# Two first units side by side in four stages, and the first tile's rest on DVE

## The edit

`Dense` has the parameter `abreast`. With 2, its PE stream takes the first two units in turn, the second one three steps behind the first: steps 0, 1, 2 of unit 0, then step 3 of unit 0 and step 0 of unit 1, and so on, until step 7 of unit 0 and step 4 of unit 1, and then steps 5, 6, 7 of unit 1. The change sets it in four stages. In `Scaled`, the `lo` of tile 0 moves from POOL to DVE, behind the scaling of tile 1, under a semaphore of its own (`lo_first`).

```diff
--- before.py
+++ after.py
@@ -958,12 +958,18 @@
     def __init__(self, sem, sbuf, source, gain, scale, halves, T):
         self.source, self.gain, self.scale, self.halves, self.T = source, gain, scale, halves, T
         self.scaled, self.hi_done, self.lo_even, self.lo_odd = sem("scaled"), sem("hi_done"), sem("lo_even"), sem("lo_odd")
+        self.lo_first = sem("lo_first")
         self.full = sbuf("full", [P, 4, T])
         self.slots = KT + 1
         self.weights = [1] * self.slots
 
     def ready(self, eng, t):
-        eng.wait_ge(self.lo_even if t % 2 == 0 else self.lo_odd, t // 2 + 1)
+        if t == 0:
+            eng.wait_ge(self.lo_first, 1)
+        elif t % 2 == 0:
+            eng.wait_ge(self.lo_even, t // 2)
+        else:
+            eng.wait_ge(self.lo_odd, t // 2 + 1)
 
     def rest(self, eng, t):
         eng.wait_ge(self.hi_done, t + 1)
@@ -983,13 +989,15 @@
 
                     self.ready(dve, t - 4)
                 dve.scalar_tensor_tensor(self.full[:, t % 4, :], self.source(t), self.gain(t), self.scale, ALU.mult, ALU.mult).then_inc(self.scaled, 1)
+            if t == 1:
+                self.rest(dve, 0).then_inc(self.lo_first, 1)
             if t >= 2 and t % 2 == 0:
                 self.rest(dve, t - 1).then_inc(self.lo_odd, 1)
             yield
 
     def pool(self, pool):
         for t in range(KT):
-            if t % 2 == 0:
+            if t >= 2 and t % 2 == 0:
                 self.rest(pool, t).then_inc(self.lo_even, 1)
             yield
         yield
@@ -2741,7 +2749,7 @@
                     units += feature_units(ws, 2 + i, h, n, w, act=tile(qm, i))
                 for i in range(IX_K + 1):
                     units += feature_units(ws, 4 + SP_Q + i, h, n, w, act=tile(early, i))
-                dense = Dense(sem, psum, ws, units, 5 + SP_Q + IX_K)
+                dense = Dense(sem, psum, ws, units, 5 + SP_Q + IX_K, abreast=2)
                 run.lanes([1] * scaled.slots + [0] * dense.slots, [dense, scaled])
             with phase(nc, run) as (sem, sbuf, psum):
                 units = feature_units(ws, 0, h, n, w, act=tile(fm, SP_K))
@@ -2841,7 +2849,7 @@
                 dense.wait_unit(act, n * t + 1)
 
             units = [unit for i in range(KT) for unit in feature_units(ws, i, lambda t: out.tile(t, T_OUT), N2, W_OUT, dve=add(i), ready=ready if i == 0 else None)]
-            dense = Dense(sem, psum, ws, units, KT)
+            dense = Dense(sem, psum, ws, units, KT, abreast=2)
             scaled = Norm(sem, sbuf, k, A, tiles_of(b.x, N2, W_OUT, OUT), T_OUT, N2, W_OUT, tile_done, merged.acc[:, 0, 0, :], merged.acc[:, 0, 1:3, :],
                           b.scale[:, 0:T_OUT],
                           cut=(lambda t: k.vec[:, ffn + t:ffn + t + 1], halves),
@@ -3507,7 +3515,7 @@
                 for p in range(TM3 // (2 * P)):
                     units += token_units(ws, 13 + 2 * p, h, S, values(2 * p * P))
                 units += features(19, FF, lambda i: tile(fox, i))
-                dense = Dense(sem, psum, ws, units, 18 + FOX_TILES)
+                dense = Dense(sem, psum, ws, units, 18 + FOX_TILES, abreast=2)
 
                 def gate_ready(dve):
                     for unit in range(4):
```

## What the kernel has to compute

```python
def second_block(x, ...):                      # third_block: the same order, other mixers
    h = concat([meta_tokens (16 rows), x (512 rows)])
    h = h + _mixer(_rmsnorm(h, attn_norm), w_in, ..., w_out)    # 528 x 1024 into many projections
    h = h + _conv_ffn(_rmsnorm(h, ffn_norm), w_up, ..., w_down)

# third block
    h = rmsnorm_3(x, norm_mix_g)               # 512 x 1024
    z = h @ w_in                               # its first product waits for h
    ...
    merged = (gates[:, :, 0] * (ya @ wb[:o_a])
              + gates[:, :, 1] * (yb @ wb[o_a:o_b])
              + gates[:, :, 2] * (yc @ wb[o_b:]))
    x = x + merged @ w_out                     # its first product waits for merged
    h2 = rmsnorm_3(x, norm_ffn_g)
    ...
```

## Where the time went without the edit

| quantity | value |
|---|---|
| time, median of 3 runs | 3054.43 us (3048.85 to 3057.22) |
| the profiled execution's own time | 3050.57 us |
| its span in the profile | 3048.6 us |
| its mean granted TensorE clock | 0.976 of full |
| PE busy | 2892.5 us (95%), 16265 matmuls |
| DVE, ACT, POOL busy | 1343.4, 1138.3, 1237.0 us (44%, 37%, 41%) |
| `lo` of one tile in `Scaled` (L970), POOL, 8 of them, min/median/max | 1657/1744/1827 ns |
| `lo` of one tile in `Scaled` (L970), DVE, 8 of them, min/median/max | 678/851/1695 ns |
| first `lo` of the second and of the third block starts at | 1093.3 and 2146.0 us |

### One profiled run, no edit

The page is one execution under the profiler, slowest core; times in us unless marked ns, Lnnn a source line. Parts: engine busy times, 40 slices in busy tenths (PEclk is TensorE's granted clock), DMA queues, the critical chain, the costliest instruction groups (busy, mean ns, idle before and its releaser), DMA issues. The chain is left out here.

```text
span 3048.6 us, 40438 instructions
## 1 busy us (share of the span) xinstructions
PE 2892.5 (95%) x16265; PEld 2360.5 (77%) x16265; DVE 1343.4 (44%) x2446; ACT 1138.3 (37%) x2067; POOL 1237.0 (41%) x595
## 2 busy tenths in 40 slices
PE   6999989999999979999998999999899999999998
PEld 4875558888988867677787989988787666778887
DVE  5237650341133233673542556532476542556620
ACT  4347662222244323443553422222343455422221
POOL 5432224454344432221222545554445423545553
PEclk9999999999999988999998999999999999999999
DMA  7310003222322211113223322233222223422332
GB/s 261 138 49 15 15 28 97 97 97 97 118 90 97 97 42 54 42 42 99 64 84 102 135 83 97 90 100 107 80 91 83 81 74 120 139 83 97 97 104 90
DMA packets 83458, 272.71 MB, mean 89 GB/s; under 512 B 9863, under 2 KB 10119, under 8 KB 83144
## 3 DMA queue, kind: packets, MB, share of 16 engines
q1 hardware_dynamic: 81936, 269.23, 26.6%
q10 hardware_dynamic: 1336, 0.89, 0.1%
HBM read 255.34 MB, written 14.75 MB: 89 GB/s over the span
## 5 line engine op out<-in xcount | busy, mean ns | idle before, releaser
L131 POOL TENSOR_TENSOR weights_lo<-weights_raw,weights_hi 128x1024 fp32r<-128x1024 f32 x415 | 1006.5, 2427 | 1350.2 <-ACT weights_hi L123 1350.0
L123 ACT ACTIVATE weights_hi<-weights_raw 128x1024 fp32r<-128x1024 f32 x415 | 437.6, 1058 | 1061.4 <-PE acc L473 598.2
L471 PE MATMUL acc<-h_hi,weights_hi 128*128 128x512 f32 (+2 forms) x1832 | 673.3, 368 | 29.3 <-POOL h_lo L1338 7.9
L472 PE MATMUL acc<-h_lo,weights_hi 128*128 128x512 f32 (+2 forms) x1832 | 647.5, 353 | 0.0
L473 PE MATMUL acc<-h_hi,weights_lo 128*128 128x512 f32 (+2 forms) x1832 | 647.3, 353 | 0.0
L471 PEld LDWEIGHTS acc<-h_hi,weights_hi 128*128 128x128 f32 x1832 | 350.8, 191 | 109.2 <-issue 55.4
L473 PEld LDWEIGHTS acc<-h_hi,weights_lo 128*128 128x128 f32 x1832 | 350.8, 192 | 45.9
L472 PEld LDWEIGHTS acc<-h_lo,weights_hi 128*128 128x128 f32 x1832 | 351.7, 192 | 42.2 <-issue 0.2
L471 PE MATMUL gate_acc<-h_hi,weights_hi 128*128 128x258 f32 (+1 forms) x528 | 169.5, 321 | 1.7 <-DVEq L191 1.7
L472 PE MATMUL gate_acc<-h_lo,weights_hi 128*128 128x258 f32 (+1 forms) x528 | 169.3, 321 | 0.0
L473 PE MATMUL gate_acc<-h_hi,weights_lo 128*128 128x258 f32 (+1 forms) x528 | 168.8, 320 | 0.0
(11 more groups left out here) (418 smaller groups left out, 5116.7 us busy)
## 6 DMA issues: line engine op xcount, KB each, us to landing
weights_raw<-in_stream SPq DMA_DIRECT2D x415, 512.0 KB, 3.5
weight_ring<-in_w_ada SPq DMA_DIRECT2D x24, 512.5 KB, 7.8
gates<-gate_tiles SPq DMA_DIRECT2D x24, 258.0 KB, 4.3
gate<-gates SPq DMA_DIRECT2D x8, 774.0 KB, 5.6
gates<-gate_tiles SPq DMA_DIRECT2D x24, 256.0 KB, 4.2
held<-gates SPq DMA_DIRECT2D x8, 768.0 KB, 5.2
flipped<-bias_rows SPq DMA_DIRECT2D x8, 320.0 KB, 4.4
x<-in_x SPq DMA_DIRECT2D x2, 1024.0 KB, 14.2
```

The lines of the kernel that those rows point to most:

```text
L123: act.activation(self.hi[:, at % CUT, :], self.raw[:, at % RAW, :], ACT.Copy).then_inc(self.hi_done, 1)
L131: pool.tensor_tensor(self.lo[:, at % CUT, :], self.raw[:, at % RAW, :], self.hi[:, at % CUT, :].bitcast(F32), ALU.subtract).then_inc(self. ...
L471: pe.matmul(out, left[0], right[0], start=start, stop=False)
L472: pe.matmul(out, left[0], right[1], start=False, stop=False)
```

## On the chip

Change in run time: -0.42%.

The changed kernel took 3040.76 us (median of 5 runs, 3034.26 to 3043.61), the kernel before 3054.43 us (also of 5, 3048.85 to 3057.22). The ratio, worked out from the runs and not from the two medians, is 0.9958 with a 95% interval of 0.9944 to 0.9971, which is 12.8 us faster (8.9 to 17.1 us).

A forecast was written before the change was run, and what follows sets the result against it. The tensor engine was taken as the bound once its inputs are there. Gains of 2.3, 1.2, 1.3 and 0.6 us, 5.4 us together, plus 1 us for the moved rest and clock made 6.4 us: 3048 us, range 3042 to 3054.

The forecast's parts named there:

- 1.2 us for the third block's start: Third block's start: tensor engine waits of 7.0 us less 5.8 us for the first tile leave 1.2 us to gain.
- 0.6 us for its projection: Third block's projection: the tensor engine waits 0.6 us for its last tile, all of it to be gained.
- It stays, since the stages behind are full of matmuls: After the four changed stages: the 6.4 us gained in all is kept to the end of the kernel.
- What can be filled is small: Four stages: fillable waits between tiles are 2.7 and 1.2 us at the starts, 1.7 and 0.6 us in the projections.
- The second block's start, 2.3 us: Second block's start: 12 matmuls moved ahead of the last tile take 2.3 us at about half clock, within 2.7 us idle.
- The second block's projection, 1.3 us: Second block's projection: 12 matmuls moved ahead take 1.3 us at full clock, within a 1.7 us wait for the last tile.
- The first tile's rest on DVE adds little, the last tile comes at nearly the same time.: Both starts: first product about 1 us earlier, later scalings pushed back; with a possible earlier clock rise, 1 us in all.
- The strongest way to the other side: Four stages: DVE delays the last tile 0.7 us, unit 2 waits about 2 us for unit 0's bank; near 3057 us.

## Review

### Why the direction was right and the size too small

**The main cause, shown.** Taking the first two units in turn fills the time in which the tensor engine waited for input tiles; at the second block's start its idle time fell from 4.9 to 3.0 us. With the side-by-side order in all four stages and the first tile's rest left on POOL the kernel took 0.9962 (0.9946 to 0.9977) of the time before, 11.6 us less. With the moved rest alone it took 0.9997 (0.9982 to 1.0012). With both block starts side by side it took 0.9970 (0.9954 to 0.9986) with the rest on DVE and 0.9983 (0.9967 to 0.9998) with it on POOL, and with the projections alone 0.9986 (0.9968 to 1.0004). In the trace of the changed kernel the four stages are shorter by 2.68, 2.30, 1.42 and 0.90 us, 7.3 us together. The whole change took 12.8 us off (8.9 to 17.1), and 12.2 us (6.4 to 18.0) when it was measured again. That leaves some 5 us for which no cause is shown.

**Which step failed.** The prediction had two terms too small: 1.2 us for the third block's start and 0.6 us for its projection, which gave 1.9 to 2.0 and 0.9 us. With these put right its sum would be about 7.5 us, or 3047 us, still inside its range. What put the time below the range is the step that nothing but the four stages changes ("It stays, since the stages behind are full of matmuls"): the kernel gained some 5 us more than the stages show. It put everything outside of them at nothing. Whether the change causes this surplus stays open, as the last paragraph of this section says.

**"What can be filled is small", by the waits of PE.** Right in kind, undersized. The prediction took the idle time between tiles from the waits: 1.2 us in the third block's start and 0.6 us in its projection. Those waits count from the modelled end of a matmul, but the next one could have started before it. In the projection the wait reads 0.63 us, while the matmuls around it start 1.02 us apart, where 0.23 us is the usual step, and the next step is 0.34 us: 0.9 us lost, and 0.90 us came back. In the third block's start one wait of 0.38 us is a step of 0.78 us. Its three waits between tiles are steps of 0.78, 0.58 and 1.23 us against 0.23 us, 1.9 us, and a slow step of 0.34 us stands behind each: 2.2 us could be filled and not 1.2. The sum had also left out 0.2 us of waits on DVE there. With the rest left on POOL the stage gained 1.90, 2.01 and 2.02 us in three traces. The 1.2 and 0.6 us should have been about 2 and 0.9. The Trainium skill, "Perfetto Trace Analysis", on the tensor engine's instruction, says that the profiler estimates the end of a matmul and doesn't observe it; the trace agrees, since 512-column matmuls of 0.39 us start 0.23 us apart.

**The second block's start, 2.3 us.** The number was right, 2.28 us with the rest on POOL and 2.68 us with it on DVE, but partly by luck. The prediction moved 12 matmuls ahead of the last tile, at 0.19 us each. In the traces tile 6 is the last one that the engine waits for, and only nine matmuls of unit 1 move ahead of it; at half clock they start 0.21 us apart, which makes 1.9 us. The rest came from the clock. Take the time from the first matmul to unit 2 and subtract what its 48 matmuls need at the step of their clock (0.21 us at 1.2 GHz, 0.12 us at 2.4 GHz). Before the change 4.9 us are left over as idle time, with the order changed and the rest on POOL 3.0 us: 1.9 us less. And 32 matmuls instead of 36 were started at 1.2 GHz, at 0.095 us more each: 0.4 us. In two further kernels with that start changed and the rest on POOL the idle time was 2.8 and 2.9 us, and 29 matmuls were started at 1.2 GHz (0.7 us); they gained 2.76 and 2.69 us. The printed waits between tiles, 2.7 us, were short of the idle time here too, but the movable work was the smaller of the two, so that did no harm.

The clock did rise sooner at this start. In six traces with the units side by side it rose 11.7 to 13.0 us after the first scaling, when 29 to 33 matmuls had been started; in four traces with one unit after the other it was 15.1 to 16.3 us and 33 to 39 matmuls. In the third block's start the clock did not help in the changed kernel: it rose at 7.3 us after the first scaling before and at 8.0 us after the change. The Trainium skill, "TensorE: Matmul & The Clock Gate", in "Part 1: The HAM clock gate", says that half rate is the default, that activity releases it, and that the moment varies from run to run. The traces agree on the last point: in two executions of the changed kernel the clock rose at 12.7 and 11.7 us.

**The second block's projection, 1.3 us.** Right: 1.42 us. Here the engine does wait for the last tile, and 12 matmuls, 0.12 us apart, go ahead of it.

**"The first tile's rest on DVE adds little, the last tile comes at nearly the same time."** The size was right: alone it gained 0.21 and 0.48 us in the two starts. The reason given for it, that DVE is full and each later scaling moves back, was not. The later rests and the last tile came 0.48 us earlier, against the first scaling, in the second block, because DVE's two first rests took 0.71 and 0.70 us where a single one had taken 1.70 us beside POOL. The first product came 1.1 us earlier (2.33 us after the first scaling instead of 3.43), and most of that was lost again in longer waits between tiles.

**The strongest way to the other side** (a later last tile, and unit 2 waiting for the bank of unit 0, 3057 us) did not come: no trace has a wait of unit 2 in these stages.

**What stays open.** 7.3 us are in the four stages; the measured 12.8 and 12.2 us are 5 us more, and that is what put the time below the range. The second figure is less firm than it looks, since the two medians behind it lie 8.6 us apart. Two things are known of the rest. First, the granted clock outside of the stages changes from run to run: within the timed runs of one kernel, taken over all of them, 0.001 less of mean clock goes with 2.7 us more time, and the kernel before alone spread from 3045 to 3075 us. Second, three kernels with both starts side by side ran at a mean clock of 0.9756, while the others on the chip of two of them had 0.9732 to 0.9737; but on another chip it was 0.9735 with both starts alone, 0.9736 with the whole change and 0.9727 before. An estimate from these figures: with the order changed everywhere and the rest on POOL the mean of the runs was 10.9 us lower, and its clock, 0.0024 higher, accounts for 6.4 us of that; for the second measurement of the whole change it was 10.8 us, of which 2.5 us go with the clock. What is left, 4.6 and 8.3 us, is near what the stages gave (6.5 and 7.3 to 7.9 us), so the surplus seems to go with the clock. The estimate is rough, as the earlier rise of the clock at the second block's start is itself part of both. Neither start alone gave a surplus: 0.9998 each. It isn't shown that the change raises the clock elsewhere, nor that it doesn't; the lower ends of the two intervals, 8.9 and 6.4 us, leave room for the 7.3 us in one of two. A range about the predicted 3048 us also should have been wider: it allowed 6 us on either side, while single runs of the kernel before lie up to 30 us apart.

### What to carry to other kernels

Where a chain of small producers feeds the first unit of a stage tile by tile, give the tensor engine a second unit to do in the gaps. The gain is the smaller of two things: the work that moves ahead of the last tile that the engine really waits for, and the gap, counted from start to start of the matmuls and not by the idle time that the profile prints. If the stage opens at half clock, also count the matmuls that are started before the clock rises; here four to seven fewer of them gave 0.4 to 0.7 us beside some 2 us from the gaps. Before a difference of a few us is believed or explained, compare the mean granted clock of the runs, and time the same span of instructions in both traces instead of the whole.

### What the runs showed of the hardware

- A subtraction of one tile on DVE (128x528, two SBUF inputs) took 1.70 us while POOL had one of its own under way, and 0.70 us where POOL was idle. Moving 1.74 us of POOL's work to DVE therefore cost DVE nothing: its first rest took 0.71 us, and its second fell from 1.70 to 0.70 us. The Trainium skill, "SBUF — State Buffer", in "Who interferes with whom", says that a DVE instruction with two SBUF inputs contends with a GpSimd instruction that reads SBUF; the trace agrees.
- Two executions that do the same work can differ by several us, and the granted clock goes with it: 7.9 us gained in four stages were lost again elsewhere in one profiled execution of the changed kernel, at a mean clock of 0.971 against 0.976. Of these, 3.0 us had been lost before the first changed stage.
